# A one-core transformer block with 32 experts: compression over 128 rows, narrow projections on strips of TensorE, and a new order of its small products

**Profiler page.** One profiled execution on the slowest core, in us unless ns is written; L12 is line 12 of the kernel. 1 busy time (PEld: TensorE's weight loads), 2 busy tenths in 40 slices (PEclk: granted clock), 3 DMA queues, 4 the chain that ended last, 5 costly groups with the idle time before them and its releaser, 6 DMA issues.

```text
span 1339.3 us, 15128 instructions
## 1 busy us (share of the span) xinstructions
PE 1254.9 (94%) x6329; PEld 621.6 (46%) x6329; DVE 281.3 (21%) x686; ACT 146.8 (11%) x328; POOL 6.2 (0%) x30
## 2 busy tenths in 40 slices
PE   6999999899999999999999998899999899999986
PEld 6868887475845433433343333333333334333321
DVE  1143223421113211221121111112211121221111
ACT  2112323100311000000000000000000000000001
POOL 1000000000000000000000000000000000000000
PEclk9998999899998999999999999999999999999999
DMA  9972223136746999989999999999999999999995
GB/s 324 269 247 104 87 102 126 64 125 251 269 161 250 429 426 428 428 336 427 428 429 429 429 428 429 429 428 427 429 429 428 428 429 427 427 428 428 427 427 226
DMA packets 63812, 456.80 MB, mean 341 GB/s; under 512 B 7133, under 2 KB 18073, under 8 KB 38809
## 3 DMA queue, kind: packets, MB, share of 16 engines
q1 hardware_dynamic: 61544, 454.59, 83.1%
q10 hardware_dynamic: 2224, 1.58, 0.4%
HBM read 455.10 MB, written 1.05 MB: 341 GB/s over the span
## 4 chain that ended last, share of the span: by engine, by line
PE 63%; DMA 32%; DVE 1%; SPq 1%; issue 1%; ACT 1%; DVEq 0%
DMA r_odd<-in_w_gu_dram 30%; PE ps L1211 25%; PE ps L839 14%; PE ps L846 8%; PE ps L1188 3%; PE ps L1204 3%; DMA ring<-in_w_down_dram 2%; PE ps L1279 2%; PE ps L999 1%; SPq L479 1%; PE ps L1300 1%; PE ps L828 1%; PE ps L1295 1%; PE ps L907 1%; PE ps L1142 0%
## 5 line engine op out<-in xcount | busy, mean ns | idle before, releaser
L1211 PE MATMUL ps<-r_odd,r_memT 128*64 128x512 f32 x1024 | 227.5, 595 | 25.7 <-DMA r_odd<-in_w_gu_dram 25.7
L1211 PE MATMUL ps<-ring,r_memT 128*64 128x512 f32 x1024 | 227.8, 595 | 24.0 <-DMA ring<-in_w_gu_dram 23.2
L1211 PE MATMUL ps<-ring,r_kx 128*64 128x512 f32 x768 | 171.1, 594 | 0.2 <-DMA ring<-in_w_down_dram 0.2
L1850 DVE TENSOR_SCALAR r_ga<-ps 128x512 f32<-128x512 f32 x32 | 22.1, 692 | 677.1 <-PE ps L1211 677.1
L1211 PEld LDWEIGHTS ps<-r_odd,r_memT 128*64 128x64 f32 x1024 | 70.9, 137 | 179.5 <-issue 129.0
L1211 PEld LDWEIGHTS ps<-ring,r_memT 128*64 128x64 f32 x1024 | 70.9, 137 | 175.8 <-issue 129.0
L839 PE MATMUL ps<-r_odd,ring 128*128 128x256 f32 x640 | 144.9, 386 | 0.0
L839 PEld LDWEIGHTS ps<-r_odd,ring 128*128 128x128 f32 x640 | 123.2, 194 | 19.4 <-issue 2.5
L1211 PEld LDWEIGHTS ps<-ring,r_kx 128*64 128x64 f32 x768 | 53.6, 137 | 114.0 <-issue 99.9
L784 ACT ACTIVATE r_ga<-r_ga 128x512 f32<-128x512 f32 x32 | 20.1, 630 | 519.3 <-DVE r_ga L1850 519.3
L1188 PE MATMUL ps<-r_dm,r_x 128*128 128x128 f32 x512 | 68.1, 289 | 1.7 <-DVE r_dm L1780 1.7
(11 more groups left out here) (311 smaller groups left out, 776.5 us busy)
## 6 DMA issues: line engine op xcount, KB each, us to landing
ring<-in_w_gu_dram SPq DMA_DIRECT2D x64, 2048.0 KB, 28.1
r_odd<-in_w_gu_dram SPq DMA_DIRECT2D x61, 2048.0 KB, 31.3
ring<-in_w_down_dram SPq DMA_DIRECT2D x48, 2048.0 KB, 22.6
r_gbx<-in_w_down_dram SPq DMA_DIRECT2D x16, 2048.0 KB, 43.9
ring<-in_w_in_dram SPq DMA_DIRECT2D x8, 2048.0 KB, 12.6
r_odd<-in_w_gu_dram SPq DMA_DIRECT2D x6, 1024.0 KB, 9.1
ring<-in_w_k_x_dram SPq DMA_DIRECT2D x2, 2048.0 KB, 10.9
ring<-in_w_v_x_dram SPq DMA_DIRECT2D x2, 2048.0 KB, 7.8
```

What stands on the lines that cost most here:

```text
L1211: last = mm(ps[n * SLOTS:(n + 1) * SLOTS, bk, :], stationary_, moving(n), start=start, stop=stop, skip_group_check=True)
L1850: V.tensor_scalar(gact, ps[:, GBK, :], 7.0, None, ALU.min).then_inc(g_limited, 1)
```

**Starting point.**

| what | before |
|---|---|
| time, median of 3 runs | 1336.62 us (1335.7 to 1337.27) |
| profiled execution | 1341.04 us, its span 1339.3 us |
| TensorE busy | 1254.9 us (94%) |
| VectorE, ScalarE busy | 281.3 us, 146.8 us |
| moved by DMA | 456.80 MB |
| chain that ended last | PE 63%, DMA 32% |
| first transposes of the input start | 10.76 us |
| first gather of the expert stage starts | 412.02 us |

**Reference program.**

```python
h = rmsnorm(x, g_mix)
proj = h @ w_in              # q, k/v, 24 gate columns, x_m, o_pre, 4+4 columns i/f, gates
# compress: 32 tokens x 64 features of each k/v head, every 16 tokens -> 15 blocks
flat = (blocks + pe)...reshape(B, n_cmp, N_KV_A, CMP_BLOCK * DH_A)
kc   = gelu(flat @ w1) @ w2  # the same for vc
x += (sigmoid(gate_a) * (y_a @ w_up_a) + sigmoid(gate_b) * (y_b @ w_up_b)) @ w_o_mix
x += cross_attention(rmsnorm(x, g_x), rmsnorm(mem, g_mem))
logits = h @ w_router + b_router          # h = rmsnorm(x, g_ffn); 32 experts, top 4
y += gate * (swiglu(h @ w_gu[e] + b_gu[e]) @ w_down[e] + b_down[e])
out = rmsnorm(x + y, g_final)
```

**Change tried.**

- Compression: a product covers two tokens of a block at once (128 rows instead of 64), in 16 steps instead of 32; each compression weight is loaded once instead of twice.
- Narrow projections (24 gate columns, 4+4 columns of the mLSTM, 32 router columns): the eight products of the sum over 1024 features go to four strips of 32 columns of TensorE; a product with a stack of identities adds the strips.
- Order: half of the mLSTM's input projection stands between the strips and their sum; the memory's transposes stand behind the compression; scores of even and odd heads alternate; the last filler is cut in two around the last head's transposes; `ub` runs ahead of `ua`; the last transposes of a residual go by token tile.
- Start: the square sum and the scaling of one token tile are done by VectorE, of the other by ScalarE; the second input tile comes on ScalarE's queue.
- Routing: the gates' softmax is moved behind the places of the first experts.
- End: the last three weight pieces come in halves; the final norm and the stores go tile by tile.

```diff
-PIECES = ["q", "kcvs", "kwg", "xm", "phik", "phiv", "op", "ga0", "ga1", "gb0", "gb1",
+PIECES = ["q", "kcvs", "kwg", "xm", "phi", "op", "ga0", "ga1", "gb0", "gb1",
           "kx0", "kx1", "vx0", "vx1", "ua", "ub", "om0", "om1", "qx0", "qx1", "ox0", "ox1"]
 
-LAST_USE = {"q": "q1", "kcvs": "ksvs", "kwg": "if", "xm": "xm1", "phik": "cmpB", "phiv": "cmpB", "op": "op1",
+LAST_USE = {"q": "q1", "kcvs": "ksvs", "kwg": "nw", "xm": "xm1", "phi": "cmpB", "op": "op1",
             "ga0": "ga1", "ga1": "ga3", "gb0": "gb1", "gb1": "gb3", "kx0": "kx1", "kx1": "kx3", "vx0": "vx1",
-            "vx1": "vx3", "ua": "ub3", "ub": "ub3", "om0": "om0_1", "om1": "om1_1", "qx0": "qx1", "qx1": "qx3",
+            "vx1": "vx3", "ua": "ua3", "ub": "ua3", "om0": "om0_1", "om1": "om1_1", "qx0": "qx1", "qx1": "qx3",
             "ox0": "ro0_1", "ox1": "ro1_1"}
-DMAS = {"kwg": 2, "phik": 2, "phiv": 2}
...
+DMAS = {"kwg": 2, "phi": 4}
...
-    g = ["gmix", "tm0", "tm1", "tm2", "tm3", "q0", "q1", "vec", "kcvc", "ksvs", "kwvw", "gn", "if", "xm0", "xm1",
-         "cmpA", "cmpB", "te0", "te1", "te2", "te3", "op0", "cmpT", "op1", "cmp2", "csA", "csB", "mt"]
+    g = ["gmix", "tm0", "tm1", "tm2", "tm3", "q0", "q1", "vec", "kcvc", "ksvs", "kwvw", "nw", "xm0", "gn", "if", "xm1",
+         "cmpA", "cmpB", "op0", "cmpT", "op1", "cmp2", "te0", "te1", "te2", "te3", "mt", "csA", "csB"]
...
+ROUTING = [("rw", 4), ("rt", 5), ("slot", 4), ("pos", 7), ("cnt", 6), ("rank", 7), ("meta", 6), ("blk", 7)]
...
-        blocks = r_dm[:, 0:2 * CMP_BLOCK * NCMP].rearrange("p (k s j) -> p k s j", k=2, s=CMP_BLOCK)
+        blocks = r_dm[:, 0:2 * CMP_BLOCK * NCMP].rearrange("p (k g s j) -> p k g s j", k=2, g=2, s=CMP_STRIDE)
...
+            sp.dma_start(x_tok[:, 0], x_dram[:, 0]).then_inc(x_loaded[0], 16)
...
-                elif name in ("phik", "phiv"):
-                    w = wslot(name, CMP_BLOCK, P)
-                    src = A["w_phi1_" + name[-1]][0].rearrange("(s d) n -> d s n", d=DA)
-                    pairs = [(w[g * DA:(g + 1) * DA], src) for g in range(2)]
+                elif name == "phi":
+                    pairs = []
+                    for kind in range(2):
+                        src = A["w_phi1_" + "kv"[kind]][0].rearrange("(s d) n -> d s n", d=DA)
+                        for half in range(2):
+                            pairs.append((phi_rows[half * DA:(half + 1) * DA, kind],
+                                          src[:, half * CMP_STRIDE:(half + 1) * CMP_STRIDE]))
...
+            def in_halves(dst, src, n, whole, rest):
+                sp.dma_start(dst[:, 0:n // 2], src[:, 0:n // 2]).then_inc(whole, 16)
+                sp.dma_start(dst[:, n // 2:n], src[:, n // 2:n]).then_inc(rest, 16)
+
             others(NE - 2)
-            odd_heads(NE // 2 - 1)
-            others(NE - 1)
+            for j in range(HEADS):
+                sp.wait_ge(odd_freed[j], NE // 2 - 1)
+                if j < 3:
+                    odd_piece(NE - 1, j)
+            in_halves(odd_slot[3], gu_dram[NE - 1, 3], 2, odd_loaded[3], rest_loaded[0])
+            in_halves(odd_slot[4], dn_dram[NE - 1, 0], 4, odd_loaded[4], rest_loaded[1])
+            s = eslot["dn1"]
+            sp.wait_ge(freed[s], NE - 1)
+            in_halves(ring[:, s].rearrange("p (k n) -> p k n", k=4), dn_dram[NE - 1, 1], 4, loaded[s], rest_loaded[2])
...
-                sp.wait_ge(out_ready, t + 1)
-                sp.dma_start(out[0, t * P:(t + 1) * P], x_tok[:, t]).then_inc(out_sem, 16)
-            sp.wait_ge(out_sem, 16 * TT)
+                for n in range(2):
+                    part = slice(n * 512, (n + 1) * 512)
+                    sp.wait_ge(out_ready, 2 * t + n + 1)
+                    sp.dma_start(out[0, t * P:(t + 1) * P, part], x_tok[:, t, part]).then_inc(out_sem, 16)
...
+            for q in range(4):
+                link(pool.affine_select(out=stack4, in_=stack4, compare_op=ALU.not_equal, fill=1.0, base=-32 * q,
+                                        pattern=[[-1, 32]], channel_multiplier=1))
...
+            act.dma_start(gmix, A["g_mix"][0].rearrange("(c p) -> c p", p=P)).then_inc(gmix_loaded, 16)
+            act.dma_start(x_tok[:, 1], A["x"][0].rearrange("(t p) d -> p t d", p=P)[:, 1]).then_inc(x_loaded[1], 16)
             act.wait_ge(consts, 1)
             square_root_table()
-            act.wait_ge(x_loaded, 32)
-            squares(0, "mix", x_tok)
+            act.wait_ge(x_loaded[0], 16)
+            nc.scalar.activation(junk["mix"][:, 0:D], x_tok[:, 0], ACT.Square, accum_out=ss[:, 0:1]).then_inc(sq_done, 1)
+            act.wait_ge(msq_ready, 1)
+            nc.scalar.activation(std[:, 0:2], msq[:, 0:2], ACT.Sqrt).then_inc(std_ready, 1)
+            act.wait_ge(first_scaled, 1)
+            nc.scalar.activation(xs[:, 0], x_tok[:, 0], ACT.Copy, scale=rstd[:, 0:1]).then_inc(xs_ready, 1)
...
-            act.wait_ge(scattered, nblk)
+                square_root_table()
+            act.wait_ge(eps_ready, 1)
             for t in range(TT):
-                nc.scalar.activation(r_hT[:, t * D:(t + 1) * D],
-                                     ps[:, YB + 2 * t:YB + 2 * t + 2, :].rearrange("p b n -> p (b n)"), ACT.Square,
-                                     accum_out=ss[:, t:t + 1]).then_inc(fin_sq, 1)
-            act.wait_ge(fin_v, 1)
-            nc.scalar.activation(std[:, 0:2], msq[:, 0:2], ACT.Sqrt).then_inc(fin_std, 1)
+                act.wait_ge(scattered[t], nblk)
+                link(nc.scalar.activation(r_hT[:, t * D:(t + 1) * D],
+                                          ps[:, YB + 2 * t:YB + 2 * t + 2, :].rearrange("p b n -> p (b n)"), ACT.Square,
+                                          accum_out=ss[:, t:t + 1]))
+                nc.scalar.activation(std[:, t:t + 1], ss[:, t:t + 1], ACT.Sqrt, scale=1.0 / D,
+                                     bias=eps_col).then_inc(fin_std, 1)
...
+            def narrow(name, cols_, src, ready=None):
+
+                o = begin(name)
+                for k in range(C):
+                    if ready:
+                        ready(k)
+                    j = 32 * (k % 4)
+                    last = mm(o[j:j + 32, 0:T], cols_(k), src[:, k, :], start=(k < 4), stop=(k >= 4),
+                              skip_group_check=True)
+                end(name, last)
+
+            narrow("nw", lambda k: w[:, k, 2 * P:2 * P + 32], hT)
+            weights("xm")
+            w = wslot("xm", C, 512)
+            end("xm0", feature_group("xm0", [stationary(w, 0), stationary(w, 1)], hT))
+
+            drained_of(pe, "nw")
             o = begin("gn")
             for t in range(TT):
-                last = token_part(o[:, t * 24:(t + 1) * 24], w[:, :, 2 * P:2 * P + 24], 24, hT, t)
+                last = mm(o[:, t * 24:(t + 1) * 24], nar4[:, t * P:(t + 1) * P], stack4[:, 0:24], start=True, stop=True)
             end("gn", last)
             o = begin("if")
-            for k in range(C):
-                for j in range(2):
-                    last = mm(o[32 * j:32 * j + HM, j * T:(j + 1) * T], w[:, k, GW + HM * j:GW + HM * j + HM], hT[:, k, :],
-                              start=(k == 0), stop=(k == C - 1))
+            for j in range(2):
+                last = mm(o[32 * j:32 * j + HM, j * T:(j + 1) * T], stack4[:, 24 + HM * j:24 + HM * j + HM], nar4,
+                          start=True, stop=True)
             end("if", last)
-            weights("xm")
-            w = wslot("xm", C, 512)
-            for n in range(2):
-                end(f"xm{n}", feature_group(f"xm{n}", [stationary(w, 2 * n), stationary(w, 2 * n + 1)], hT))
-
-            weights("phik")
-            weights("phiv")
+            end("xm1", feature_group("xm1", [stationary(w, 2), stationary(w, 3)], hT))
+
+            weights("phi")
...
+            for step in range(CMP_STRIDE):
                 for g in range(2):
                     for kind in range(2):
                         a = 32 * (2 * g + kind)
-                        last = mm(oo[g][a:a + NCMP, 0:P], blocks[g * DA:(g + 1) * DA, kind, s],
-                                  (wk, wv)[kind][g * DA:(g + 1) * DA, s], start=(s == 0), stop=(s == CMP_BLOCK - 1))
-                        if s == CMP_BLOCK - 1 and kind == 1:
+                        last = mm(oo[g][a:a + NCMP, 0:P], blocks[:, kind, g, step], phi_rows[:, kind, step],
+                                  start=(step == 0), stop=(step == CMP_STRIDE - 1))
+                        if step == CMP_STRIDE - 1 and kind == 1:
                             end(("cmpA", "cmpB")[g], last)
 
-            pe.wait_ge(xs_ready, 4)
-            for n in range(4):
-                transpose4(f"te{n}", mem_tok, n)
             weights("op")
...
+            oo = [begin("csA"), begin("csB")]
+            for t in range(TT):
+                for c in range(PAIRS):
+                    for half in range(2):
+                        a = (t * PAIRS + c) * CW
```

(155 more changed lines are left out.)

53 lines of the change are left out of this document (23 added, 30 removed).

**Estimate beforehand.** TensorE bounds the time up to the first expert, DMA at 428 GB/s the expert stage. Gains of about 23.7 us ahead, plus 1.8 and 2 at the end, some 27 less 2, gave 1311.5 us, 8 in 10 between 1306 and 1320.

**Effect.** The kernel now needs 1.6% less time.

The changed kernel takes 1315.68 us (median of 6 runs, 1310.81 to 1317.4); the kernel before took 1336.28 us beside it. The ratio is 0.9841, with a 95% interval of 0.9823 to 0.9858. The forecast was 1311.5 us, in a range of 1306 to 1320.

A forecast was written before the change was run, and what follows sets the result against it.

The forecast's parts named there:

- Strips, compression and alternating scores: Ahead of the experts: compression minus 3.6 us, gate and mLSTM columns on four strips minus 6.6, alternating compressed scores minus 1.9.
- The memory's transposes behind the compression: Ahead of the experts: moving them there hides 1.4 us of issue and a wait of 0.5, minus 1.9.
- I take off 2 for drains and waits that turn up: Whole kernel: 2 us taken off the summed gain of some 27 for drains and waits appearing on the new order.
- The routing: Router falls from 3.5 to about 2.2 us with its extra drain; gates' operations leave VectorE's 1.2 us chain: minus 2.5.
- The last head: Cut filler covers TensorE's waits of 2.6 and 1.9 us, new up-projection order one of 0.7: minus 5.
- The start: Start of the kernel: saves about 1 us, as the wait for GpSimd's constants grows.
- The end: Half the last gate-up piece's 3.7 us of products under the transfer, minus 1.8; final norm by tile, minus 2.
- Turned tiles: Ahead of the experts: transposes by tile save about 0.6 us, twice.
- The way to be slower: Strips don't overlap and changed slot release opens expert-stream gaps, as about 7 us near 570 to 600: 1343 us; slower 0.02.

**Why the prediction was right, and where its steps missed.**

The forecast was 1311.5 us, between 1306 and 1320; 1315.68 was measured. The main cause of the outcome is the one it named: TensorE limits the 400 us ahead of the experts (in the changed kernel it is busy for 373 of 379 us there), and the expert stream, bound by DMA at 428 GB/s, passes what is saved there on to the end. In the traces the first expert's products start 20.9 us earlier (419.72 to 398.80), and ahead of the last pair of experts the lead is still 20.6. Three parts were put on the kernel before by themselves. The new front (strips, compression, order of the small products), with the router's sums in a PSUM bank that no other group was still using, gave 9.65 us, the last head's part 6.1, and the end 1.8, which is not clear of none: 17.5 of the 20.6 us. Of what makes up the other 3 only the routing was tried, by putting the old one back (1.1 to 2.6 us, not clear of none).

That the time fell inside the range is in part luck. The terms below that came short do so by some 7 to 9 us, and the total by only 4.2. About 1 us more than forecast came in the last head; the rest is not assigned. Some of it is the clock, which no term had: from the first head's scores to the second's the six traced executions with the new front take about 18 or 19.6 us, the four with the old one 19.5 to 20.5, for the same work.

- **Strips, compression and alternating scores: as forecast.** Eight sums over strips and their small sums were to take 2.3 us in place of 8.9; they take 2.2. Compression fell from 7.2 to 3.7, the compressed scores from 3.9 to 2.0. The Trainium skill, page TensorEngine Tiling (Array Packing), section Available Configurations, lists four tiles of 128 rows by 32 columns, and by its section Key Properties tiles work independently. The trace agrees: 16 instructions on strips in 1.00 us, 32 of full width in 7.10, so 63 ns against 222 for the same 256 columns.
- **The memory's transposes behind the compression: as forecast,** 1.9 us. They take 1.9 us in one go, before 3.4 with a gap of 1.4, and the wait of 0.5 ahead of the scores is gone.
- **"I take off 2 for drains and waits that turn up": too small, and this is the step that failed.** TensorE now comes to the transpose of the compression's sums earlier than VectorE, which copies these sums only behind the convolution and the mLSTM's rows: a wait of 2.6 us, then a mean granted clock of 0.57 from 80 to 84 us, with 1.2 GHz for most of it, and the next products take 8.7 us instead of 7.1. With VectorE's four copies moved ahead of the mLSTM's rows, and nothing else changed, the kernel took 1308.35 us. In the traces 4.8 us of that lie at this place, more than twice the whole allowance; 3.0 arose in the routing, where the clock was low for 4 us instead of 10, and the edit does not explain those. That the time comes near the forecast's sum without the allowance (some 27 us off 1336.6, 1309.6) is therefore luck as well.
- **The routing: forecast 2.5 us, not shown.** The router was to fall from 3.5 to 2.2 us; from the last turned tile to its sums it is 4.3. The strips' sums share PSUM bank 4 with the last turned tile, so all of them wait 1.2 us until that tile is drained, and their sum waits for a further drain; the old router's products began on the tiles that were ready. The gates' operations did leave VectorE's chain, but the second residual, 3.6 us at half clock, took their place ahead of the gather. With the old routing put back the kernel took 1318.24 us in the same shared bank and 1316.79 in a free one, against 1315.68; both ranges overlap that of the changed kernel. The new routing in a free bank was not run.
- **The last head: forecast 5 us, 6.1 measured alone,** 8.2 in the traces. Covering waits of 2.6, 1.9 and 0.7 us also removes the half clock behind them, 0.51 from 254 to 261 us in the kernel before. Ten added products that do nothing but fill two of these waits in the kernel before held the clock at 1.00 and brought the stretch from the last head's scores to the up projections from 27.4 to 24.8 us; in the whole time this was too little to show (1335.09 against 1335.95).
- **The start: forecast a gain of 1, the trace has a loss of 0.4** (first transposes at 11.14 us instead of 10.76). TensorE's first wait for GpSimd's constants grew from 5.2 to 6.6 us, as the forecast allowed for, but the chain runs through the input: its last tile lands at 7.8 us, before at 6.4.
- **The end: forecast 3.8, alone 1.8** and not clear of none; the traces have 3.5 (24.1 at the end against a lead of 20.6). The first half of the last gate-up piece now runs under the transfer of the second, as forecast.
- **Turned tiles: forecast 1.2.** From the first turned pair to the next products 9.18 us instead of 9.64, twice: 0.9.
- **The way to be slower** was that the strips don't overlap and gaps open in the stream. The strips overlap (63 ns against 222), and the stream kept its lead. A gap opened where it was not looked for: the new front alone, with the old table of PSUM banks, gained only 3.0 us, because the router's sums fell into the bank of the last turned tile. With these sums in a free bank it gained 9.65. The changed kernel's own table leaves its strips in such a bank.

**What to carry to other kernels.**

When TensorE's work ahead of a point gets shorter, list for each engine what stands in its queue ahead of the operation that TensorE will now ask for sooner: VectorE's four copies of the compression's sums were free before and cost 4.8 us after. Price a wait on TensorE with the products behind it at half clock as well as by its length: a wait of 2.6 us was followed by 1.6 us more for the next products. After any change in the number of groups, look again at which group each PSUM bank follows: two numbers swapped in a table were worth 6.6 us in one kernel (the old kernel with the new front alone). In the changed kernel with the old routing the same swap gave 1.5 us, within the scatter.

**What the runs showed of the hardware.**

The scatter of this kernel goes with TensorE's granted clock. Of 21 runs of the kernel before, those with a mean granted clock of 0.987 to 0.989 took 1338.5 to 1340.8 us, those with 0.991 to 0.992 took 1335.2 to 1337.6, those with 0.993 to 0.994 took 1331.1 to 1333.5; a further 13 runs follow the same order, within 1 us of these bounds. The changed kernel took 1310.81 us in its run at 0.998 and 1317.4 in one at 0.993.

The clock also fell where the rows show TensorE busy. In the traced execution of before the compressed scores (15 columns each) and the transposes behind them ran from 98 to 102 us, with a gap of 0.5 us ahead of them. The stages by window there (busy us and instructions of PE, PEld, VectorE, ScalarE, GpSimd, then the granted clock, DMA share and GB/s):

```profile
94.00:100.00 6.00, 5.53 (x41) 3.51 (x39) 0.41 (x3) 0.60 (x1) 0.00 (x0) 1.00 0.31 94
100.00:111.00 11.00, 11.00 (x38) 8.96 (x38) 6.66 (x22) 2.60 (x10) 0.00 (x0) 0.53 0.37 142
111.00:120.00 9.00, 9.00 (x44) 7.92 (x43) 0.00 (x0) 1.97 (x5) 0.00 (x0) 1.00 0.00 0
```

TensorE is busy through all eleven microseconds, at 1.2 GHz for most of them. In the traced executions of three other kernels that have the old front as well the mean there was 0.69. The Trainium skill, page TensorE: Matmul & The Clock Gate, section HAM oscillation, tells of waits for DMA that leave the next products at the low clock; the trace of the changed kernel agrees behind its wait of 2.6 us for VectorE (0.57 from 80 to 84 us). Here the low clock stands behind small products and a gap of 0.5; which of the two brought it is not shown.
